# Hybrid diffusion step: mLSTM mask moved from TensorE to VectorE, last token mix cut in groups, and three reorderings in the middle stage

### Which function is being tuned?

```python
# RWKV columns: mix every column with its neighbours in time
zc = z[..., OFF_C:]
zc = zc + mu * (0.5 * (_shift_prev(zc) + _shift_next(zc)) - zc)
r, k, v, dw, da, dg = jnp.split(zc, C_SPLITS, axis=-1)
dw = jnp.tanh(dw.reshape(bsz, t, N_DIR, DECAY_RANK))
w_log = -jax.nn.softplus(-(w0 + jnp.einsum('btrj,rjc->btrc', dw, w2))) - 0.5
decay = jnp.exp(-jnp.exp(w_log.astype(f32)))

# mLSTM: one chunk; the mask is the -inf above the diagonal of the exponents
b = jnp.cumsum(fc, axis=-1)
logw = jnp.where(tri, b[..., :, None] - b[..., None, :] + ic[..., None, :], -jnp.inf)
m_t = jnp.maximum(jnp.max(logw, axis=-1), log_inter)
s = jnp.einsum('rbhtd,rbhsd->rbhts', qc, kc) * jnp.exp(logw - m_t[..., None])
num = jnp.einsum('rbhts,rbhsv->rbhtv', s, vc) + g_inter[..., None] * jnp.einsum('rbhtk,rbhkv->rbhtv', qc, C)

# RWKV-7: one token (the kernel does 64 tokens at a time, with a triangular solve)
sa = jnp.einsum('rbhvk,rbhk->rbhv', S, -kkt)
S = S * wt[..., None, :] + sa[..., None] * (kkt * at)[..., None, :] + vt[..., None] * kt[..., None, :]
y = jnp.einsum('rbhvk,rbhk->rbhv', S, rt)
```

### What was edited?

1. The last token mix of `front` (the third `vc` slab) is done in three groups of three tiles, each as soon as its third of the sums is copied out of PSUM, rather than all nine tiles at once after the last copy.
2. The mask of the mLSTM exponents is no longer written by TensorE. VectorE adds it while it copies the exponents from PSUM to `E` (`mask_exponents`), and ScalarE takes the exponential in place in `E`. TensorE's next exponents then wait for that copy rather than for the exponential.
3. The order of the mLSTM steps on TensorE, ScalarE and VectorE is shifted: `exponents` run one step further ahead, `keys`, `gate_v`, `R.exp` and `invert_keys` move.
4. In each RWKV round VectorE makes the diagonal blocks of both lanes before the two level masks (`C.LP`); TensorE waits for those masks before it turns the values, and GpSimd adds the identity to the masks after its other work.
5. In each RWKV round ScalarE takes the tangents of the next decays behind the first q and u copies of that stretch instead of ahead of them.

```diff
--- before.py
+++ after.py
@@ -778,6 +778,22 @@
                         op0=ALU.mult, op1=ALU.add)
                 ins.then_inc(mixed, 1)
 
+            def mix_by_groups(n):
+                t, (x, slots) = turn_of[n], place(n)
+                m = mu_col(n)
+                dve.wait_ge(mixed, t)
+                for g in range(NG):
+                    z = S.ZP[t % 2][:, g * GRP:(g + 1) * GRP].rearrange("p (s w) -> p s w", s=PER_GROUP)
+                    c = slice(g * PER_GROUP * P, (g + 1) * PER_GROUP * P)
+                    y, sm = by_slot(x[:, c], PER_GROUP), by_slot(S.SM[:, c], PER_GROUP)
+                    dve.wait_ge(drained, last_unit[n] + 1 - (NG - 1 - g))
+                    nc.vector.tensor_tensor(sm, z[:, :, 0:P], z[:, :, 2:P + 2], ALU.add).then_inc(sides, 1)
+                    nc.vector.tensor_scalar(y, z[:, :, 1:P + 1], one_mu[:, m:m + 1], None, ALU.mult).then_inc(own, 1)
+                    dve.wait_ge(sides, t + g + 1)
+                    dve.wait_ge(own, t + g + 1)
+                    ins = nc.vector.scalar_tensor_tensor(out=y, in0=sm, scalar=half_mu[:, m:m + 1], in1=y, op0=ALU.mult, op1=ALU.add)
+                ins.then_inc(mixed, 1)
+
             def mix(n):
                 t, (x, slots) = turn_of[n], place(n)
                 z = S.ZP[t % 2][:, 0:slots * HALO].rearrange("p (s w) -> p s w", s=slots)
@@ -918,7 +934,7 @@
                 kind = SLABS[n]
                 if n == FIRST_OF["kb"]:
                     gate_magnitude()
-                (conv if kind in ("q", "kb") else mix)(n)
+                (conv if kind in ("q", "kb") else mix_by_groups if n == padded[-1] else mix)(n)
                 if n == FIRST_OF["kb"]:
                     gate_log()
                 if n == slab("kb", 1):
@@ -1027,7 +1043,7 @@
     ident = S.const("ident")
     ST = 4
 
-    names = ("k_turned", "weighted_k", "update", "updated", "scored", "exponents", "exped", "weighted_scores", "numerator",
+    names = ("k_turned", "weighted_k", "update", "updated", "scored", "exponents", "masked_exponents", "exped", "weighted_scores", "numerator",
              "inter", "summed", "den_abs", "den_max", "den_inv", "quotient", "h_added", "turned", "stored")
     f = {k: S.sem("mlstm_" + k) for k in names}
     lora_loaded, states_loaded, a_loaded = S.sem("lora_loaded"), S.sem("mlstm_states_loaded"), S.sem("gmlp_loaded")
@@ -1164,16 +1180,13 @@
             def exponents(st):
                 slot, d, r0 = step(st)
                 if st:
-                    wait(pe, "exped", st)
+                    wait(pe, "masked_exponents", st)
                 else:
                     wait(pe, "weighted_k", 2 + OTHERS)
-                neg = L.NEG[:, d, :].unsqueeze(1).to_broadcast([P, NP, P])
-                for b in range(2):
-                    nc.tensor.matmul(S.PS[b][:, 0:NP * P].rearrange("p (h t) -> p h t", h=NP), ident, neg, start=True, stop=False)
                 for h in range(H):
                     o, r = S.PS[h % 2][:, (h // 2) * P:(h // 2 + 1) * P], slice(r0, r0 + H)
                     mm = nc.tensor.matmul(o, ident[r, r0 + h:r0 + h + 1].to_broadcast([H, P]),
-                                          S.x2_rows[r, slot * P:(slot + 1) * P], start=False, stop=(h >= H - 2))
+                                          S.x2_rows[r, slot * P:(slot + 1) * P], start=True, stop=True)
                 mm.then_inc(f["exponents"], 1)
 
             def numerator(st):
@@ -1263,22 +1276,23 @@
                     R.decay(pe, 0, 6)
                 elif u == 6:
                     v_turn()
+                elif u == 7:
+                    exponents(0)
                 if u in MODS:
                     modulate()
-            exponents(0)
             scores(0)
+            exponents(1)
             modulate()
             v_mix(0)
             v_mix(1)
-            exponents(1)
+            exponents(2)
+            numerator(0)
             modulate()
-            numerator(0)
-            exponents(2)
             numerator(1)
             scores(1)
+            exponents(3)
             modulate()
             inter(2)
-            exponents(3)
             numerator(2)
             modulate()
             inter(3)
@@ -1307,10 +1321,9 @@
 
             def exps(st):
                 slot, d, r0 = step(st)
-                wait(act, "exponents", st + 1)
-                wait(act, "weighted_scores", st - 1)
+                wait(act, "masked_exponents", st + 1)
                 for h in range(H):
-                    ins = nc.scalar.activation(E[st % 2][:, slot_of(h), :], S.PS[h % 2][:, (h // 2) * P:(h // 2 + 1) * P], ACT.Exp,
+                    ins = nc.scalar.activation(E[st % 2][:, slot_of(h), :], E[st % 2][:, slot_of(h), :], ACT.Exp,
                                                bias=S.tok_near[:, 4 + slot, r0 + h:r0 + h + 1])
                 ins.then_inc(f["exped"], 1)
 
@@ -1363,15 +1376,15 @@
                     modulate()
             act.wait_ge(k_kept, 3 * NP)
             exps(0)
-            for d in range(2):
-                R.exp(act, 0, d)
-            invert_keys(2)
+            R.exp(act, 0, 0)
             exps(1)
             modulate()
-            modulate()
+            R.exp(act, 0, 1)
+            invert_keys(2)
             exps(2)
             modulate()
             exps(3)
+            modulate()
             modulate()
             modulate()
 
@@ -1435,6 +1448,16 @@
                     link(ins)
                 else:
                     ins.then_inc(far_done, 1)
+
+            def mask_exponents(st):
+                slot, d, r0 = step(st)
+                wait(dve, "exponents", st + 1)
+                wait(dve, "weighted_scores", st - 1)
+                neg = L.NEG[:, d, :].unsqueeze(1).to_broadcast([P, NP, P])
+                for b in range(2):
+                    ins = nc.vector.tensor_tensor(E[st % 2][:, NP * b:NP * b + NP, :],
+                                                  S.PS[b][:, 0:NP * P].rearrange("p (h t) -> p h t", h=NP), neg, ALU.add)
+                ins.then_inc(f["masked_exponents"], 1)
 
             def weigh_scores(st):
                 wait(dve, "scored", st // 2 + 1)
@@ -1541,21 +1564,25 @@
                     dve.wait_ge(R.cs_set, 1)
                     for d in range(2):
                         R.sum(dve, 0, d)
-                    keys(0)
+                    mask_exponents(0)
+            keys(0)
             a_norm.divide(dve, 0, VN)
+            mask_exponents(1)
             weigh_scores(0)
             keys(1)
+            weigh_scores(1)
+            mask_exponents(2)
+            gate_v(0)
+            finish(0)
             keys(2)
-            gate_v(0)
-            weigh_scores(1)
-            finish(0)
+            mask_exponents(3)
+            weigh_scores(2)
+            finish(1)
             gate_v(1)
             R.wait_keys(dve)
             for d in range(2):
                 R.b_rows(dve, 0, d)
                 R.a_rows(dve, 0, d)
-            weigh_scores(2)
-            finish(1)
             weigh_scores(3)
             finish(2)
             finish(3)
@@ -2007,6 +2034,8 @@
             spread_pe(pe, n, behind)
         if n == 0:
             beside_at(pe, "spread")
+        if n is not None:
+            done(pe, "masked_l", n, lanes(n))
         beside_pe(pe, n, early[0:1], None)
         if r is not None:
             q_pe(pe, r, 1)
@@ -2168,19 +2197,19 @@
             first_act(act, n, d)
         if n == 0:
             beside_at(act, "copies")
-        if a is not None:
-            for d in range(lanes(a)):
-                tanh_act(act, a, d)
-            for d in range(lanes(a)):
-                sw_act(act, a, d)
-        if n == 0:
-            beside_at(act, "tanh")
         places = beside(n)
         for i in range(LEVELS):
             s = 2 + i if r is not None and 2 + i < len(steps(r)) else None
             if s:
                 q_act(act, r, s)
                 u_act(act, r, s)
+            if i == 0 and a is not None:
+                for d in range(lanes(a)):
+                    tanh_act(act, a, d)
+                for d in range(lanes(a)):
+                    sw_act(act, a, d)
+            if i == 0 and n == 0:
+                beside_at(act, "tanh")
             beside_act(act, n, places[i][0])
             beside_act(act, n, places[i][1])
             grown_act(act, n, i, 0)
@@ -2347,9 +2376,10 @@
         if n is not None:
             for d in range(lanes(n)):
                 done(dve, "gram_l", n, d + 1)
+                blocks_dve(dve, n, d)
+            for d in range(lanes(n)):
                 nc.vector.tensor_tensor(C.LP[:, d, :, :, :].rearrange("p c q n -> p (c q) n"), by_block(bank(d)),
                                         mask(d, LEVELS, 2 * NP), ALU.mult).then_inc(f["masked_l"].sem, 1)
-                blocks_dve(dve, n, d)
         solve_first = r is not None and n is not None and is_near(r)
         if r is not None and not solve_first:
             state_dve(dve, r, 0)
```

(9 more changed lines are left out.)

### What does the profiler show before the change?

The page is one execution under the profiler, slowest core; times in us unless marked ns, Lnnn a source line. Parts: engine busy times, 40 slices in busy tenths (PEclk is TensorE's granted clock), DMA queues, the critical chain, the costliest instruction groups (busy, mean ns, idle before and its releaser), DMA issues. The chain is left out here.

```text
span 819.7 us, 19715 instructions; the slowest of 8 cores (797.1 to 819.7 us)
## 1 busy us (share of the span) xinstructions
PE 714.9 (87%) x8817; PEld 642.6 (78%) x8817; DVE 390.1 (48%) x823; ACT 268.7 (33%) x553; POOL 95.6 (12%) x96
## 2 busy tenths in 40 slices
PE   1788999999999978889886978887788789999996
PEld 0268999999999965556585867786677689999996
DVE  2178600699654335853846585844663431110001
ACT  2176333532323028622352535443432111110000
POOL 0100103321422000020202040201330000000000
PEclk9769999999999989966797979785689888889998
DMA  9955002221120118542300000000000899775800
GB/s 278 339 189 164 1 3 101 61 69 52 52 78 26 24 46 291 200 186 85 124 18 31 4 13 4 2 4 2 2 4 3 249 339 324 247 252 177 291 1 30
DMA packets 18436, 89.43 MB, mean 109 GB/s; under 512 B 1840, under 2 KB 4272, under 8 KB 14128
## 3 DMA queue, kind: packets, MB, share of 16 engines
q1 hardware_dynamic: 18288, 88.16, 32.8%
q0 software_dynamic: 64, 0.00, 0.0%
HBM read 86.97 MB, written 1.19 MB: 108 GB/s over the span
## 5 line engine op out<-in xcount | busy, mean ns | idle before, releaser
L1762 PE MATMUL banks<-early 64*64 64x64 f32 (+2 forms) x1824 | 75.6, 239 | 14.5 <-ACT early L2141 4.1
L1762 PEld LDWEIGHTS banks<-early 64*64 64x64 f32 (+2 forms) x1824 | 66.8, 151 | 24.2 <-issue 13.0
L477 PE MATMUL banks<-h_high_r,w_high_r 128*128 128x390 f32 (+1 forms) x400 | 78.0, 335 | 2.9 <-ACT h_high_r L549 2.6
L477 PE MATMUL banks<-h_high_r,w_low_r 128*128 128x390 f32 (+1 forms) x400 | 74.4, 329 | 0.0
L477 PE MATMUL banks<-h_low_r,w_high_r 128*128 128x390 f32 (+1 forms) x400 | 74.0, 328 | 0.0
L477 PEld LDWEIGHTS banks<-h_high_r,w_high_r 128*128 128x128 f32 x400 | 68.5, 194 | 5.3 <-issue 2.9
L413 POOL TENSOR_TENSOR w_low_r<-early,w_high_r 128x1024 fp32r<-128x1024 f32 x19 | 46.0, 2425 | 213.0 <-ACT w_high_r L533 213.0
L2589 PE MATMUL banks<-early 128*128 128x144 f32 x448 | 65.3, 317 | 3.2 <-DVE early L2751 2.9
L477 PEld LDWEIGHTS banks<-h_high_r,w_low_r 128*128 128x128 f32 x400 | 67.7, 193 | 0.0
L2589 PEld LDWEIGHTS banks<-early 128*128 128x128 f32 x448 | 64.6, 217 | 3.6 <-issue 3.1
L477 PEld LDWEIGHTS banks<-h_low_r,w_high_r 128*128 128x128 f32 x400 | 67.1, 192 | 0.3 <-DVE h_low_r L738 0.3
(11 more groups left out here) (322 smaller groups left out, 1235.1 us busy)
## 6 DMA issues: line engine op xcount, KB each, us to landing
early<-in_w SPq DMA_DIRECT2D x23, 1024.0 KB, 8.0
early<-in_w_mod SPq DMA_DIRECT2D x10, 1536.0 KB, 8.0
early<-in_w_in SPq DMA_DIRECT2D x29, 512.0 KB, 3.5
mlstm_columns<-in_w SPq DMA_DIRECT2D x9, 1024.0 KB, 5.3
early<-in_x SPq DMA_DIRECT2D x3, 1560.0 KB, 38.6
rwkv_columns<-in_w_mod_first SPq DMA_DIRECT2D x2, 2048.0 KB, 18.6
early<-in_w_mod_first SPq DMA_DIRECT2D x2, 2048.0 KB, 30.4
early<-in_w_out SPq DMA_DIRECT2D x4, 1024.0 KB, 13.1
```

The lines of the kernel that those rows point to most:

```text
L477: mm = nc.tensor.matmul(bank[:, 0:width], w[:, slot, k, :], x[:, g, k, 0:width], start=(q == 0 and k == 0), stop=(q == 2 and k == KB - 1))
L1762: return (lambda: nc.tensor.matmul(out, left, right, start=start, stop=stop)), flag
```

### How fast was the old version?

| | |
|---|---|
| median of 3 runs | 817.35 us (816.91 to 821.9) |
| profiled execution, its own time | 821.44 us |
| span of its slowest core | 819.7 us (cores: 797.1 to 819.7) |
| PE busy | 714.9 us (87%) |
| DVE busy | 390.1 us (48%) |
| ACT busy | 268.7 us (33%) |
| POOL busy | 95.6 us (12%) |

### What was expected?

It took VectorE as the path at the first block's end, TensorE's list in the mLSTM stretch, and VectorE's list through the rounds' block solve. 817.4 - 2.6 - 7 - 1 = 806.8 us; predicted 807 us, range 799 to 815.

### Faster or slower?

Change in run time: -1.0%.

| | before | after |
|---|---|---|
| median | 817.35 us (813.94 to 821.9, 5 runs) | 809.35 us (808.41 to 848.49, 5 runs) |
| ratio to before, 95% interval | | 0.9897 [0.9853, 0.9941] |
| span of the slowest core in the traced execution | 819.7 us | 807.6 us |
| PE / DVE / ACT busy on that core | 714.9 / 390.1 / 268.7 us | 701.3 / 398.7 / 269.8 us |

What follows compares the result with a forecast made beforehand.

Steps and rivals of the forecast that it cites:

- The end of the first block: End of `front`, VectorE the path: 1.6 us of mixing behind the last copy for 4.2, so 2.6 us less.
- The mLSTM stretch: 342.45 to 391.41 us, TensorE's list almost unbroken: four mask writes go, about 7.3 us; some 2 us given back; 7 us less expected.
- The charge: mLSTM stretch: VectorE's list becomes tighter; waits for the second `gate_v` and for the last weighted scores give back some 2 us.
- The rounds: RWKV rounds, VectorE's list the path through the block solve: the two reorderings give net 1 us less.
- The tangents behind the u copy: RWKV rounds, ScalarE: the earlier q copy gains about 1 us, but the first gram then waits for the tangents.
- The masks behind the blocks: RWKV rounds, VectorE: only 0.67 us of waiting for spread sums, so little gain; GpSimd's later identity additions may collide with the solve.
- The wait for the spread sums: RWKV rounds: VectorE waited only 0.67 us for these sums, so the reordered masks gain little.
- The forecast's way to the other side: TensorE gets low clock through the mLSTM stretch into the rounds: about 821 us; chance of over 1% slower 0.06.

### Why was the prediction right, and where a step of it was wrong?

"Low clock" is the time in which TensorE's granted clock was at its lower level, 1.2 GHz. "At equal clock" means that a straight line of the length of a stretch against its time of low clock, fitted to all cores of the ten traced kernels, has taken out the differences in that time.

The forecast was 807 us, 10 us less than before, from three terms: 2.6 us at the end of the first block, 7 us in the mLSTM stretch, 1 us in the RWKV rounds. The kernel took 809.35 us, 8.0 us less. The main cause is the mLSTM part, the mask on VectorE together with the new order of the steps: it shortens the stretch from the second block's start to the first gram of the rounds from 88.0 to 81.1 us at equal clock (88.5 to 82.4 as traced). The kernel with that part alone undone, everything else kept, took 87.6 us there. That the total came out 2 to 3 us from the forecast is in part luck, as the reasons behind two of the three terms were wrong.

*The end of the first block: right.* The forecast read 1.6 us of mixing behind the last copy for 4.2 us; the trace shows 1.8 us, and the next block starts 2.6 us earlier as the mean of eight cores (301.9 to 299.4). A last operation that follows the last input of a block is on the path with its whole length, so a third of it is a third of the time.

*The mLSTM stretch: right in its size, wrong in its reason.* The forecast took four mask writes off TensorE's list, about 7.3 us, and charged about 2 us for VectorE's tighter list. These two make 5.3 us, not the 7 us of the sum; the only thing named for the rest is that the first exponents move ahead, without a price. The charge was seen: TensorE waits for the second `gate_v` for 1.1 us on five cores and 3.0 us on three. But the writes alone don't give 7 us. With the mask moved to VectorE and the steps in their old order the stretch was 85.9 us at equal clock, 2.1 us less than before; with the new order and the mask left on TensorE it was 85.7 us, 2.3 us less; with both 81.1, 6.9 us less. In the old order the masked copy stands behind `keys(2)` on VectorE, the exponential and ScalarE's copy of the modulation rows come later, and TensorE waits 6.75 us for these rows, where it waited 2.1 us before; in the changed kernel that wait is gone. TensorE's list looked unbroken in the profile of before because its own work covered that chain. Take the work away and the chain shows. The new order issues the exponents a step earlier and moves `keys` and `invert_keys` behind the copies; only then are the writes worth their time: put back beside VectorE's copy they cost 5.3 us. The forecast named the two edits as one term, and did not see that either alone is worth only about 2 us.

*The rounds: wrong at equal clock; as traced, the sign is open.* The forecast was 1 us less. The traces show 3.7 us less (239.6 to 235.9 us), but also 22 us less of low clock in the rounds (66.5 to 44.0 us), and at 0.27 us for each of these, 6.2 us of time. At equal clock the changed rounds take 236.8 us (mean of five kernels) and the old ones 234.7 (mean of three): for the same clock the reorderings cost about 2 us. So the shorter rounds came with the clock and not out of VectorE's and ScalarE's lists, where the forecast had looked for them. Whether the clock came with the reorderings is not settled. In each of three sessions the traces with both reorderings had less low clock in the rounds (44.0 us; 42.0, 51.3 and 43.6 us; 37.5 us) than the trace with neither (66.5, 53.3 and 50.8 us), and as traced the rounds were then 3.7, 1.0 and 0.8 us shorter in the mean. Two steps failed:

- The tangents behind the u copy. The forecast saw that the first gram would wait for them and set the earlier q copy against it, on balance a small gain. The wait is the larger: with the high clock throughout, from the first copy of the level stage to the grown one it is 7.59, 7.59 and 6.77 us in the third, fourth and fifth round, where it is 7.13, 5.99 and 6.43 us with the tangents put back ahead. That is 2.4 us, and TensorE waits 1.6 us for a tangent in the fourth round. With the tangents put back the rounds are at 235.0 us at equal clock in place of 237.2 us.
- The masks behind the blocks. The wait for the spread sums, 0.67 us, went, as read. GpSimd's identity additions then fell into the solve, which the forecast had as a possibility and gave no price: the solve takes 0.7 to 1.4 us longer in four rounds. With the masks put back the rounds are at 236.7 us at equal clock, 0.5 us less with 0.55 us of uncertainty on each; gain and loss about cancel. By the Trainium skill, page "SBUF — State Buffer", section "Who interferes with whom", a VectorE instruction with two SBUF inputs contends with a GpSimd instruction that reads SBUF, and one with at most one SBUF input, outside the engine's two-port modes, does not. The trace agrees: VectorE's additions of two SBUF operands went from 0.25 and 0.23 us to 0.78 and 0.65 us beside GpSimd's identity additions, while the products out of PSUM stayed at 0.23 us.

At equal clock the parts sum to -2.6 - 6.9 + 2.1 = -7.4 us, close to the measured -8.0 us. The traced executions differ by 11.5 us as the mean of the cores, mainly because of the clock in the rounds.

*The forecast's way to the other side*, about 821 us if the low clock held through the whole mLSTM stretch, did nearly happen on single cores: five cores had it for 24 to 36 us between the last update and the first gram and took 40 to 46 us, three had it for 7 to 10 us and took 35 to 37 us. But the mean over the cores hardly moved, 29.7 to 31.6 us of low clock in the whole stretch. In these traces less work on TensorE did not bring more of the low clock in the mean.

What stays open: the timed ratios of the variants are less sharp than the stretches, because the time is that of the slowest of eight cores. The kernel with the mLSTM part undone had a ratio of 0.9933 [0.9883, 0.9982], lower than the levels at equal clock would have it (2.6 us less and 2 us more). The mean over all eight cores of the timed executions behind the ratios is sharper. In one session it was 797.1 us for the kernel before, 792.6 us with the mLSTM part undone, 794.1 us with the mask on both engines, 797.1 us with the mask on VectorE in the old order, and 788.6 us with the mLSTM part kept and the reorderings of the rounds undone. The last of these is 8.5 us under the kernel before at nearly the same granted clock (0.921 and 0.923 of full speed). With 2.6 us of that for the end of the first block, 5.9 us are left for the mLSTM part, so it shows in the time too. The kernel with the mask on VectorE in the old order is no faster than the kernel before. The changed kernel was not timed beside these, so the time doesn't say whether the reorderings of the rounds help. But the kernels with both of them were granted a higher clock in the mean of these executions, 0.924 to 0.933 beside 0.921 to 0.923 for the kernels with neither in that session, and 0.939 beside 0.924 in another.

### What carries over to other kernels?

When an engine's list looks full, ask what chain on the other engines it covers before you count removed work as gained time: here the removal was worth 2 us in the old order and about 5 us in one that started the chain earlier. Before an operation is moved behind another, look for who reuses its buffer: the bank that the tangents read held up the next gram. And where the granted clock varies from core to core, compare stretches at equal clock over all cores, and then ask whether the clock came with the change: here the rounds were 3.7 us shorter as traced and 2 us longer at equal clock.

### What did the runs show of the hardware?

- In one execution the cores differ in how long they have the low clock in the same stretch: 7 to 36 us in the mLSTM steps of the changed kernel, for 35.2 to 46.1 us of time, though every core runs the same list. A us of low clock cost 0.40 us there and 0.27 us in the rounds, less than the 0.5 us that 1.2 GHz in place of 2.4 GHz would cost if all of the path were TensorE's. By the windows view of the kernel before (stretch, length, busy us of PE, PEld, DVE, ACT, POOL, then granted clock, DMA share and GB/s):

```profile
301.80:391.40 89.60, 81.72 (x484) 52.78 (x484) 50.89 (x107) 45.34 (x106) 6.94 (x12) 0.82 0.55 192
391.40:637.50 246.10, 199.25 (x5511) 174.52 (x5508) 150.16 (x344) 100.89 (x225) 40.77 (x57) 0.82 0.05 15
637.50:819.00 181.50, 167.93 (x1266) 165.63 (x1266) 34.01 (x108) 19.17 (x60) 0.00 (x0) 0.90 0.65 215
```

- `finish` took 182 to 183 us in the traces of the kernel before and the changed one, with a granted clock of 0.81 for 60 to 66 us of it, and 171 to 172 us in the six later traces, on two other chips, in which that level did not occur there. On a third chip two cores had it for 155 to 159 us of `finish` and took 197 to 198 us, while the other six never had it there. The kernel with the grouped mix alone, same view:

```profile
620.00:794.00 174.00, 158.41 (x1270) 155.23 (x1266) 34.56 (x110) 19.22 (x60) 0.00 (x0) 0.96 0.66 225
```

- A VectorE addition of two SBUF operands that takes 0.25 us alone took 0.78 us beside GpSimd's additions, one of 0.23 us took 0.65 us: a loss of 0.4 to 0.5 us, about twice its own length. The solve is a chain of 14 such short steps, and it grew by 0.7 to 1.4 us in four of six rounds.
